# A mixture-of-experts stage with one loop body for every block of rows

## The chip, the cores and the metric

The kernel runs on one core of one Trainium2 chip. The metric is the device time of one execution in microseconds (us). The core has a matrix engine (PE, its weight loads shown as PEld), a vector engine (DVE), an activation engine (ACT), a general engine (POOL) and a queue engine (SP), which issues most of the loads. Each engine has its own sequencer, which runs register instructions, tests, branches and waits on semaphores and hands the rest to the engine; the trace marks what a sequencer does itself with a q (PEldq for PE's).

## The reference, cut to what matters

Two transformer blocks follow each other on 256 tokens of width 1024. All of the first, and the token mixer of the second, stay as they are. What is concerned is the end of the second block: a mixture of 32 experts, of which each token takes two, and the layer norm behind it.

```python
x = layer_norm(alpha * x + (1.0 + gt1) * y, ln_g[l, 0], ln_b[l, 0])
h = x * (1.0 + sc2) + sh2
y = hier_moe(h, w_route_grp[l], w_route_exp[l], w_gate[l], w_up[l], w_down[l])
x = layer_norm(alpha * x + (1.0 + gt2) * y, ln_g[l, 1], ln_b[l, 1])
# hier_moe: the best of 4 groups, the best 2 of its 8 experts, their gates; for each expert
# e, over the rows xb of the tokens that chose it:
hb = jax.nn.silu(xb @ w_gate[e]) * (xb @ w_up[e])      # 1024 -> 512
yb = (hb @ w_down[e]) * gate                           # 512 -> 1024, added to its token's row
```

With 256 tokens and two experts each, an expert has 16 rows on average.

## The kernel before

**How an expert is worked.** Rows are taken in blocks of SLOTS = 32. With the ranks of the tokens in each expert known (`rank`, `count_i`), DVE makes a 0/1 matrix `sel` for a block (L2156); PE multiplies it with the tokens (`gather`, L1160), so that the four column groups of 32 of PE's array each hold a quarter of the rows' width; ACT copies that out (L1576), PE turns it (L1170), and DVE scales and shifts it into `xsel` (L2174, L2176). `gate_up` (L1207) is 32 products in column groups, ACT takes the silu (L1590), DVE the product (L2190), PE turns it (L1213), ACT copies it (L1596), and `down` (L1224) is 16 products. The result stands in four quarters on four groups of partitions. ACT copies two quarters (L1601) and DVE multiplies two (L2199) and then the copied ones (L2201), so that the block's 32 rows stand side by side in `y3`.

**How outputs are placed.** `y3` and the weighted selection `selg3` hold the rows of three experts. Once in three experts PE turns the selection (L1177) and adds the rows to their tokens with four products of 512 columns (`place`, L1187), in PSUM banks 0 to 3, which hold the sum over all experts.

**Blocks beyond the first.** An expert with more than 32 rows runs the further blocks first, in a loop over the blocks 1 to 7 with a test in it (L1267, L1268; L1609 on ACT, L2209 on DVE). This body (`pe_more`) gathers, turns, works, and places one block, one step behind the other. An expert with 32 rows or fewer jumps over the loop (L1266). The first block of every expert (`pe_first_block`) gathers the next expert's rows while it runs. Of the 32 experts two have more than 32 rows and at most 64, so there are 34 blocks.

**Order and loads.** Two experts are written out (PEELED), and the others are a loop of ten turns with three expert bodies (NSLOT = 3 buffers of weights). In the third of these (`parted`) PE does the gate half, then the gather, then the up half, because the gate's load may land before the up's. Each expert has three loads of 2048 KB on SP's queue (L484). SP loads the expert that is three further on into a buffer when PE has finished with it: gate and up when `gate_up_free` says so, which PE raises at the first gather or turn behind `gate_up`, and down when `expert_done` does, which PE raises in a drain behind each expert (L1271).

**The end.** After the last expert PE turns the last selection and places the last rows one bank after the other (L1292); DVE takes the statistics of a bank as it is ready (L2235), centres (L2242) and finishes (L2248) each of the two tiles of 128 tokens, ACT takes the statistics of the second tile, and SP stores a tile at a time (L522).

**The begin.** Between the last products of the mixer and the routing, `keep_warm` (L1072) runs products whose results are not used.

Of the kernel before, what the change touches and what calls it, by code (L numbers as in the profile page):

```python
# [104 lines left out]
def build_program(nc, I, out):  # L105

    ctx = ExitStack()
    with ctx:
# [14 lines left out]
        small = sb("small", [P, 418])  # L123
# [127 lines left out]
        eps, rooted = small[:, 416:417], small[:, 417:418]  # L251
# [81 lines left out]
        last_sums, last_squares = unit(8, 0, D), unit(8, D)  # L333
# [9 lines left out]
        xsel = [unit(1, T * i, T * (i + 1)).rearrange("p (k s) -> p k s", k=KD) for i in range(NSLOT)]  # L343
        sel = [unit(1, 768 + 64 * i, 832 + 64 * i).rearrange("p (j s) -> p j s", j=NT) for i in range(NSLOT)]
        xsel_over = unit(5, 704, 704 + T).rearrange("p (k s) -> p k s", k=KD)
# [5 lines left out]
        selg3, selg_over = (unit(3, 512 + T * i, 512 + T * (i + 1)).rearrange("p (j c) -> p j c", j=NT) for i in range(2))  # L351
        y3, y_over = unit(4, 0, D), unit(4, D)
# [16 lines left out]
        gt_row2 = unit(3, 1024)  # L369
# [31 lines left out]
        def after(step_name, n):  # L401
# [21 lines left out]
            "mixed_ready", "gt_done", "gt_ready", "ln_gb_loaded", "x4_ready", "x4_added", "yhalf_copied")  # L423
        sem("route_loaded", "route_scaled", "route_summed", "route_row_ready", "wo_done", "res_ready", "res_turned", "rT_ready", "stats_ready", "xhat_ready", "logits_done", "exps_in", "exps_ready", "chosen_ready", "ranks_done",
            "tables_ready", "gate_up0_loaded", "gate_up1_loaded", "gate_up2_loaded", "downs0_loaded", "downs1_loaded", "downs2_loaded", "parted_up_loaded", "gate_up_free", "expert_done", "sel_ready", "xs_done", "xs_ready",
            "gate_up_done", "gate_act", "h_ready", "h_turned", "hT_ready", "down2_done", "yexp_ready", "placed", "selg_turned", "selgT_ready", "xs_scaled", "experts_summed", "x5_ready", "xrows_ready", "xs_turned", "selg_ready", "ada_rows_ready", "ada_turned")
# [4 lines left out]
        def _(sp):  # L431
# [73 lines left out]
            def load_expert(e, s, done):  # L505
                sp.wait_ge(S["gate_up_free"], done)
                load_matrix(e, s, 0)
                load_matrix(e, s, 1)
                sp.wait_ge(S["expert_done"], done)
                load_matrix(e, s, 2)  # L510

            with sp.Fori(1, NE // NSLOT) as i:
                for s in range(NSLOT):
                    load_expert(i * NSLOT + s, s, i * NSLOT + s - 2)
            for e in range(NE - PEELED, NE):
                load_expert(e, e % NSLOT, e - 2)
# [3 lines left out]
            for j in range(NT):  # L520
                sp.wait_ge(S["x5_ready"], j + 1)
                sp.dma_start(out.rearrange("b (j p) d -> p (b j) d", p=P)[:, j, :], x[:, j, :]).then_inc(S["stored"], 16)  # L522
            sp.wait_ge(S["stored"], 32)

        @block.tensor
        def _(pe):
# [599 lines left out]
            keep_warm(12, 3)  # L1126
# [3 lines left out]
            for k in range(KD):  # L1130
                m = pe.matmul(ps[:, 6 + k // 4, (k % 4) * P:(k % 4 + 1) * P], mod[:, 40 + k:41 + k].broadcast_to([P, P]), ident, start=True, stop=True)
            m.then_inc(S["gt_done"], 1)
            def clear(banks):

                for b in banks:
                    pe.matmul(ps[:, b, :], ident, y3[:, 0:HALF], start=True, stop=False, skip_group_check=True)

            pe.wait_ge(S["yexp_ready"], 1)
# [9 lines left out]
            blocks, gathers, places = (pe.alloc_register(n) for n in ("pe_blocks", "pe_gathers", "pe_places"))  # L1148
            for r in (blocks, gathers, places):
                pe.reg_mov(r, 0)  # L1150

            def gather(s, again=False, frees=None):

                before = pe.snap(gathers)
                if again:
                    pe.wait_ge(S["xs_ready"], before)
                pe.wait_ge(S["sel_ready"], before + 1)
                for j in range(NT):
                    for q in range(4):
                        m = pe.matmul(ps[q * SLOTS:(q + 1) * SLOTS, 4, 0:T], sel[s][:, j, :], x[:, j, q * T:(q + 1) * T], start=(j == 0), stop=(j == 1))  # L1160
                        if frees is not None and j == 0 and q == 0:
                            m.then_inc(frees, 1)
                m.then_inc(S["xs_done"], 1)
                pe.reg_add(gathers, gathers, 1)

            def turn_gathered():

                pe.wait_ge(S["xrows_ready"], pe.snap(gathers))
# [4 lines left out]
            def turn_selection(src, selected):  # L1173

                pe.wait_ge(S["selg_ready"], selected)
                for j in range(NT):
                    m = pe.transpose(ps[:, 6, j * P:(j + 1) * P], src[:, j, :], ident)  # L1177
                m.then_inc(S["selg_turned"], 1)

            def place(rows, n):  # L1180

                turned = pe.snap(places) + 1
                pe.wait_ge(S["yexp_ready"], n * 4 + 3)
                pe.wait_ge(S["selgT_ready"], turned)
                for j in range(NT):
                    for half in range(2):
                        m = pe.matmul(ps[:, 2 * j + half, :], selgT[:, j * P:(j + 1) * P], rows[:, half * HALF:(half + 1) * HALF],  # L1187
                                      start=False, stop=False, skip_group_check=True)
                m.then_inc(S["placed"], 1)
                pe.reg_add(places, places, 1)  # L1190
# [6 lines left out]
            def gate_up(s, n, rows, parted=None, between=None):  # L1197

                pe.wait_ge(S["xs_ready"], n)
                for quarters in ((0, 1), (2, 3)) if parted is not None else ((0, 1, 2, 3),):  # L1200
                    if parted is not None and quarters[0] == 2:
                        between()
                        up_loaded(s, parted)
                    for k in range(KD):
                        for q in quarters:
                            w = (gate_w, up2_w)[q // 2][s].rearrange("p (k c) -> p k c", k=KD)[:, k, (q % 2) * T:(q % 2 + 1) * T]
                            m = pe.matmul(ps[q * SLOTS:(q + 1) * SLOTS, 5, 0:T], rows[:, k, :], w, start=(k == 0), stop=(k == KD - 1))  # L1207
                    m.then_inc(S["gate_up_done"], 2 if parted is None else 1)

            def turn_hidden(n, frees=None):  # L1210
                pe.wait_ge(S["h_ready"], n + 1)
                for t in range(2):
                    m = pe.transpose(ps[:, 5, T + t * P:T + (t + 1) * P], hrows[:, t * P:(t + 1) * P], ident)  # L1213
                    if frees is not None and t == 0:
                        m.then_inc(frees, 1)
                m.then_inc(S["h_turned"], 1)

            def down(s, n):
                dw = down2_w[s].rearrange("p (k c) -> p k c", k=4)
                pe.wait_ge(S["yexp_ready"], n * 4 + 3)  # L1220
# [8 lines left out]
            def pe_first_block(s, uses, group_start, parted):  # L1229

                n, gathered = pe.snap(blocks), pe.snap(gathers)
                if parted:
                    gate_up(s, gathered, xsel[s], uses, lambda: gather((s + 1) % NSLOT))
                    turn_hidden(n, frees=S["gate_up_free"])
                else:
                    gate_up(s, gathered, xsel[s])
# [1154 lines left out]
```

## Time and profile before

| | |
|---|---|
| median of 3 runs | 1298.68 us (1296.22 to 1298.76) |
| the profiled execution | 1302.08 us |
| its span, first to last instruction | 1300.3 us |
| mean granted clock of PE | 0.965 of full speed |
| PE busy | 1151.0 us (89%) |
| DVE / ACT / POOL busy | 484.0 / 245.7 / 236.7 us |
| read from memory | 332.22 MB |

The expert stage is the last third of the span: its first `gate_up` begins at 829 us, its last `down` ends at 1287 us. A row of a timeline is the start in us, the busy time in us, the engine, line and operation, the tiles and shapes, the number of records, and in brackets how long the engine was idle before and what ended that. Each product of 32-bit numbers leaves two matmul records, so 64 records are 32 products. In brackets, "issue" means that the engine waited for nothing that the profile shows, and its sequencer was busy with something else. A row of one line's instructions has the shortest, median and longest duration in ns, and then the first and last start in us. PEclk is the clock that PE was granted: 1.0 is 2.4 GHz, 0.5 is 1.2 GHz.

### The profile page before, as it was taken

What the parts mean: (1) busy time and instruction counts of PE and PEld (TensorE: products, weight loads), DVE (VectorE), ACT (ScalarE), POOL (GpSimd) and SP (SyncE); (2) the same over time, 40 slices, a digit from 0 to 9 for tenths busy, and PEclk for the clock granted to TensorE, in tenths of its full rate; (3) what the DMA queues carried; (4) which work ended last, traced back from release to release, by engine and by line L of the source; (5) the groups of instructions that cost most, each with busy time, mean ns of one, the idle gap of its engine ahead of it and who ended that gap; (6) DMA issues with size and microseconds to landing.
All of it is one profiled execution on the core that took longest, in us unless ns stands there. A gap on an engine that the chain in (4) does not pass through costs nothing.

```text
span 1300.3 us, 22619 instructions
## 1 busy us (share of the span) xinstructions
PE 1151.0 (89%) x8992; PEld 804.4 (62%) x8993; DVE 484.0 (37%) x1089; ACT 245.7 (19%) x564; POOL 236.7 (18%) x160
## 2 busy tenths in 40 slices
PE   7999989998999999999998999777888667788776
PEld 5646489998448878888868885533444333444432
DVE  2203155567662614342564312422332212333224
ACT  1302023332001211064111101211111101111112
POOL 0460056888770000000102000300000000000000
PEclk9899999999999999999998999989999878999888
DMA  9337737653437454432443095699999999599996
GB/s 341 130 129 299 284 131 291 244 208 129 143 133 238 130 194 171 152 130 83 112 130 130 1 369 217 227 373 401 429 430 428 428 427 428 242 429 429 429 428 252
DMA packets 88169, 334.86 MB, mean 258 GB/s; under 512 B 24353, under 2 KB 25505, under 8 KB 72882
## 3 DMA queue, kind: packets, MB, share of 16 engines
q1 hardware_dynamic: 71488, 331.83, 65.2%
q10 hardware_dynamic: 16626, 2.24, 1.1%
q8 instruction: 41, 0.67, 0.2%
q14 instruction: 14, 0.11, 0.0%
HBM read 332.22 MB, written 1.84 MB: 257 GB/s over the span
## 4 chain that ended last, share of the span: by engine, by line
PE 73%; DMA 16%; DVE 5%; issue 4%; ACT 1%; POOL 0%; SPq 0%; DVEq 0%
PE ps L539 18%; PE ps L1207 10%; PE ps L708 8%; DMA main<-in_w_up 8%; DMA main<-in_w_gate 5%; PE ps L777 5%; PE ps L549 4%; PE ps L594 4%; PE ps L1224 3%; PE ps L1093 2%; DMA main<-in_l_ffn_w_up 2%; PE ps L1187 2%; PE ps L1160 1%; PE ps L970 1%; DMA main<-in_l_gla_w_out 1%
## 5 line engine op out<-in xcount | busy, mean ns | idle before, releaser
L1207 PE MATMUL ps<-main 128*32 128x256 f32 x2176 | 182.2, 423 | 77.9 <-issue 39.5
L539 PE MATMUL ps<-main 128*128 128x256 f32 x1088 | 239.4, 382 | 0.0
L539 PEld LDWEIGHTS ps<-main 128*128 128x128 f32 x1088 | 207.5, 191 | 32.7 <-issue 4.6
L1207 PEld LDWEIGHTS ps<-main 128*32 128x32 f32 x2176 | 93.2, 121 | 165.0 <-issue 114.6
L708 PE MATMUL ps<-main 128*128 128x128 f32 x1232 | 140.5, 276 | 4.5 <-DMA main<-in_l_ffn_w_up 2.0
L708 PEld LDWEIGHTS ps<-main 128*128 128x128 f32 x1232 | 138.5, 192 | 6.5 <-issue 3.5
L2190 DVE TENSOR_TENSOR main<-main,ps 64x256 f32<-64x256 f32 x34 | 14.4, 423 | 203.0 <-ACT main L1590 127.6
L777 PE MATMUL ps<-main 128*128 128x512 f32 x154 | 68.2, 605 | 3.6 <-DVE main L1773 3.6
L1224 PE MATMUL ps<-main 128*32 128x256 f32 x1088 | 65.8, 381 | 4.9 <-ACT main L1596 3.5
L1902 DVE SCALAR_TENSOR_TENSOR main<-ps,cols,main 128x255 f32<-128x255 f32 (+2 forms) x72 | 33.0, 480 | 69.7 <-ACT main L1451 68.0
L549 PE MATMUL ps<-main 128*128 128x512 f32 x128 | 55.6, 594 | 0.7 <-DVE main L1985 0.6
L777 PEld LDWEIGHTS ps<-main 128*128 128x128 f32 x154 | 29.6, 194 | 41.4 <-issue 36.4
L1160 PE MATMUL ps<-main 128*32 128x256 f32 x560 | 42.5, 389 | 12.8 <-DMA main<-in_w_up 8.3
L1590 ACT ACTIVATE main<-ps 64x256 f32<-64x256 f32 x34 | 12.8, 375 | 214.9 <-PE ps L1207 214.9
L1224 PEld LDWEIGHTS ps<-main 128*32 128x32 f32 x1088 | 36.2, 109 | 25.4 <-issue 11.6
L2309 POOL TENSOR_TENSOR main<-main,consts 128x2048 f32<-128x2048 f32 x1 | 4.5, 4532 | 246.4 <-DVE main L1982 246.4
L594 PE MATMUL ps<-main 128*128 128x512 f32 x112 | 48.2, 592 | 0.0
L2281 POOL TENSOR_TENSOR main<-main 128x512 f32<-128x512 f32 x22 | 28.4, 1293 | 108.3 <-DVE main L1653 76.4
L1187 PE MATMUL ps<-main 128*128 128x512 f32 x96 | 43.4, 595 | 2.8 <-DVE main L2201 2.8
L1601 ACT ACTIVATE main<-ps 32x256 f32<-32x256 f32 x68 | 25.4, 373 | 104.8 <-PE ps L1224 104.0
L2199 DVE TENSOR_TENSOR main<-ps,main 32x256 f32<-32x256 f32 x68 | 28.8, 423 | 43.5 <-PE ps L1224 42.4
L1788 DVE TENSOR_TENSOR ps<-main,ps 128x128 f32<-128x128 f32 x88 | 25.9, 296 | 45.9 <-PE ps L708 37.7
(386 smaller groups left out, 1421.9 us busy)
## 6 DMA issues: line engine op xcount, KB each, us to landing
main<-in_w_up SPq DMA_DIRECT2D x32, 2048.0 KB, 23.6
main<-in_w_gate SPq DMA_DIRECT2D x32, 2048.0 KB, 19.1
main<-in_w_down SPq DMA_DIRECT2D x32, 2048.0 KB, 26.5
main<-in_w_in SPq DMA_DIRECT2D x15, 2048.0 KB, 7.9
main<-in_w_ada SPq DMA_DIRECT2D x12, 2048.0 KB, 9.9
main<-in_l_ffn_w_up SPq DMA_DIRECT2D x22, 1024.0 KB, 4.8
main<-in_l_gla_w_in SPq DMA_DIRECT2D x6, 2048.0 KB, 17.6
main<-in_l_ffn_w_down SPq DMA_DIRECT2D x11, 1024.0 KB, 5.1
```

The lines of the kernel that those rows point to most:

```text
L539: m = pe.matmul(ps[:, banks[m4 // 2], (m4 % 2) * T:(m4 % 2) * T + T], chunk8(n)[:, k, m4 * P:(m4 + 1) * P], act[:, k, :], start=(k == 0), ...
L549: m = pe.matmul(ps[:, banks[j], :], act[:, k, j * P:(j + 1) * P], chunk8(n)[:, k, :], start=(k == 0), stop=(k == KD - 1))
L594: m = pe.matmul(ps[:, b, :], left[:, k, :], right[:, k, :], start=(start and k == 0), stop=(stop and k == 3), skip_group_check=True)
L708: m = pe.matmul(ps[:, b, 0:P], left[:, k, :], right[:, k, :], start=(first and k == 0), stop=(k == 3), skip_group_check=True)
L777: m = pe.matmul(ps[:, PART_BANK[name], :], left, right, start=(p == 0), stop=(p == NPAIR - 1))
L1160: m = pe.matmul(ps[q * SLOTS:(q + 1) * SLOTS, 4, 0:T], sel[s][:, j, :], x[:, j, q * T:(q + 1) * T], start=(j == 0), stop=(j == 1))
L1187: m = pe.matmul(ps[:, 2 * j + half, :], selgT[:, j * P:(j + 1) * P], rows[:, half * HALF:(half + 1) * HALF], start=False, stop=False, skip ...
L1207: m = pe.matmul(ps[q * SLOTS:(q + 1) * SLOTS, 5, 0:T], rows[:, k, :], w, start=(k == 0), stop=(k == KD - 1))
L1224: m = pe.matmul(ps[q * SLOTS:(q + 1) * SLOTS, 7, 0:T], hidT[:, kt % 2, (kt // 2) * SLOTS:(kt // 2 + 1) * SLOTS], dw[:, kt, q * T:(q + 1) * ...
L1902: m = dve.scalar_tensor_tensor(out=dnT[:, n, gap:], in0=ps[:, b, (n % 2) * T:(n % 2 + 1) * T - gap], scalar=col("dn_conv")[:, tap * 24 + n ...
L2199: dve.tensor_tensor(dst[a:a + SLOTS, part], ps[rows, 7, 0:T], gt_row2[rows, part], ALU.mult).then_inc(S["yexp_ready"], 1)
L2281: pool.tensor_tensor(t[:, 0], w[:, 0:4, 1, :], w[:, 4:8, 1, :], ALU.add).then_inc(made("up_tables"), 1)
```

## The change

**One body.** Each expert now runs a loop over the eight possible blocks (0 to 7) with a test in it, on PE, DVE and ACT, and the counts are raised to at least 1. There is no second body for further blocks. On ACT and DVE the 32 experts are one loop; PE keeps two written out and three in a loop.

**Next block gathered meanwhile.** Inside each block PE gathers the block that follows, which DVE selects by arithmetic on registers: the next block of the same expert if there is one, else the first block of the next expert.

**Row groups place outputs.** DVE scales all four quarters of `down`'s result in one instruction (`y_quarters`). The weighted selection is made four times side by side, and `place` is eight products, each of one group of 32 partitions: 32 rows by 128 columns by 256, a quarter into its own bank. It runs in every block, for the block before.

**Loads counted by blocks.** SP loads the count of the expert that used the buffer, adds its blocks to a register, and waits for `gate_up_done` and `down2_done`. The drain and the two semaphores are gone.

**Begin and end.** `keep_warm` goes from 12 to 4, the row of gates from 8 products of 128 columns to 8 of 32. After the last placement DVE takes the statistics of the first tile by quarters while ACT sums the halves of the second tile, and DVE finishes and SP stores by halves.

```diff
+            sp.wait_ge(S["tables_ready"], 2)
...
-            def load_expert(e, s, done):
-                sp.wait_ge(S["gate_up_free"], done)
+            def load_expert(e, s):
+                count = sp.value_load(count_i[0:1, bass.ds(e - NSLOT, 1)], min_val=1, max_val=T)
+                sp.reg_add(done, done, (count + SLOTS - 1) >> 5)
+                blocks = sp.snap(done)
+                sp.wait_ge(S["gate_up_done"], blocks * 2)
                 load_matrix(e, s, 0)
                 load_matrix(e, s, 1)
-                sp.wait_ge(S["expert_done"], done)
+                sp.wait_ge(S["down2_done"], blocks)
                 load_matrix(e, s, 2)
...
-            keep_warm(12, 3)
+            keep_warm(4, 3)
...
+            def place(n, last=False):
+                pe.wait_ge(S["y_scaled"], n + 1)
+                pe.wait_ge(S["selgT_ready"], n + 1)
                 for j in range(NT):
+                    for q in range(4):
+                        rows = slice(q * SLOTS, (q + 1) * SLOTS)
+                        m = pe.matmul(ps[:, q, j * T:(j + 1) * T], selgT[rows, j * P:(j + 1) * P], y_quarters[rows, :],
+                                      start=False, stop=last, skip_group_check=True)
...
+            def pe_block(s, uses, parted):
                 n = pe.snap(blocks)
...
+                pe.wait_ge(S["xs_ready"], n + 1)
+                gate_up(s, (0, 1) if parted else (0, 1, 2, 3))
+                gather(n + 1)
+                if parted:
+                    up_loaded(s, uses)
+                    gate_up(s, (2, 3))
+                turn_hidden(n)
+                place(n)
+                turn_selection(n)
+                turn_gathered(n + 1)
+                pe.wait_ge(S[f"downs{s}_loaded"], uses * 16)
+                down(s, n)
+
+            def pe_expert(e, s, uses, parted=False):
+                count = pe.value_load(count_i[0:1, bass.ds(e, 1)], min_val=1, max_val=T)
+                with pe.Fori(0, T // SLOTS) as b:
+                    with pe.If(count > b * SLOTS):
+                        pe_block(s, uses, parted)
...
-                with pe.If(count > SLOTS):
-                    with pe.Fori(1, T // SLOTS) as b:
-                        with pe.If(count > b * SLOTS):
-                            pe_more(s, uses)
-                pe_first_block(s, uses, group_start, parted)
-                pe.drain().then_inc(S["expert_done"], 1)
...
+            place(pe.snap(blocks), last=True)
...
+            with act.Fori(0, NE) as e:
+                count = act.value_load(count_i[0:1, bass.ds(e, 1)], min_val=1, max_val=T)
+                with act.Fori(0, T // SLOTS) as b:
+                    with act.If(count > b * SLOTS):
+                        act_block()
...
                 dve.wait_ge(S["down2_done"], n + 1)
-                dve.wait_ge(S["placed"], used)
-                for q in range(2, 4):
...
+                dve.tensor_tensor(y_quarters, ps[:, 7, 0:T], gt_quarters, ALU.mult).then_inc(S["y_scaled"], 1)
...
+            dve.wait_ge(S["experts_summed"], 1)
+            for h in (1, 0):
+                if h == 0:
+                    dve.wait_ge(S["sums_copied"], 1)
+                for q in range(2 * h, 2 * h + 2):
+                    m = dve.bn_stats(out=last_parts[:, q, :], in_=ps[:, q, 0:T])
```

The first place is PE in the second expert body of the loop, from `gate_up` to `down`, before the change:

```order
L1207 MATMUL ps<-main 32x256 x32
L1154 ISA
L1160 MATMUL ps<-main 32x256 x8
L1164 ISA
L1213 MATMUL ps<-consts,main 128x128 x2
L1170 MATMUL ps<-consts,main 128x128 x2
L1244 REGISTER_ALU
L1220 ISA
L1224 MATMUL ps<-main 32x256 x16
L1227 REGISTER_ALU
```

The same body after the change, with its own line numbers: L1213 is `gate_up`, L1174 `gather`, L1219 `turn_hidden`, L1198 `place`, L1188 and L1181 the turns of the selection and of the gathered rows, L1227 `down`:

```order
L1213 MATMUL ps<-main 32x256 x32
L1171 REGISTER_ALU
L1174 MATMUL ps<-main 32x256 x8
L1219 MATMUL ps<-consts,main 128x128 x2
L1198 MATMUL ps<-main 128x256 x8
L1188 MATMUL ps<-consts,main 128x128 x2
L1181 MATMUL ps<-consts,main 128x128 x2
L1248 REGISTER_ALU
L1227 MATMUL ps<-main 32x256 x16
L1230 REGISTER_ALU
```

Placement and the turn of the selection moved into every body, between the hidden rows' turn and `down`.

The second place is PE between the `down` of an expert and the `gate_up` of the next, where an expert's further blocks are tested for (the drain is not among the rows). Before the change:

```order
L1227 REGISTER_ALU
L1262 ISA
L1262 TENSOR_LOAD main
L1262 ISA x2
L1266 COMPARE_AND_BRANCH
L1267 UNCONDITIONAL_BRANCH
L1267 ISA
L1268 COMPARE_AND_BRANCH
L1249 ISA
```

After the change, from the register addition behind `down` to the first register instruction of the next body:

```order
L1230 REGISTER_ALU
L1254 UNCONDITIONAL_BRANCH
L1253 REGISTER_ALU
L1253 COMPARE_AND_BRANCH
L1252 ISA
L1252 TENSOR_LOAD main
L1252 ISA x2
L1253 UNCONDITIONAL_BRANCH
L1253 ISA
L1254 COMPARE_AND_BRANCH
L1234 ISA
```

The loop's step and its closing test (L1253) now stand behind every expert's last product, ahead of the load of the next count; the test in the loop (L1254) leads past the whole body to that step. Before, one test (L1266) led past the loop.

## Rows read from the trace of the kernel before

**Rows 1.** The page: memory traffic in 40 slices, and the loads of one matrix.

```profile
GB/s 341 130 129 299 284 131 291 244 208 129 143 133 238 130 194 171 152 130 83 112 130 130 1 369 217 227 373 401 429 430 428 428 427 428 242 429 429 429 428 252
...
main<-in_w_up SPq DMA_DIRECT2D x32, 2048.0 KB, 23.6
```

**Rows 2.** Stretches of 30 us: busy us by engine, PEclk, DMA share, GB/s.

```profile
1100.00:1130.00 30.00, 24.21 (x276) 12.52 (x270) 6.54 (x18) 4.32 (x12) 0.00 (x0) 0.94 0.55 225
```

**Rows 3.** Timeline of PE, three experts in a row at 1120 to 1160 us.

```profile
1123.59 3.43 PE L1207 MATMUL ps<-main 128*32 128x256 f32 x30 [1.29 <-issue]
...
1131.68 0.44 PE L1213 MATMUL ps<-consts,main 128*128 128x128 f32 x2 [0.53 <-DVE main L2190]
...
1136.35 3.66 PE L1207 MATMUL ps<-main 128*32 128x256 f32 x64 [1.84 <-issue]
...
1148.65 3.66 PE L1207 MATMUL ps<-main 128*32 128x256 f32 x64 [1.39 <-issue]
1152.12 1.05 PE L1160 MATMUL ps<-main 128*32 128x256 f32 x16
1153.36 0.44 PE L1213 MATMUL ps<-consts,main 128*128 128x128 f32 x2 [0.19 <-DVE main L2190]
1153.67 0.44 PE L1170 MATMUL ps<-consts,main 128*128 128x128 f32 x2
1154.26 1.93 PE L1224 MATMUL ps<-main 128*32 128x256 f32 x32
1157.47 2.78 PE L1207 MATMUL ps<-main 128*32 128x256 f32 x24 [1.28 <-issue]
```

**Rows 4.** PE's sequencer behind a `place`, with the loop over further blocks.

```profile
L1190 PEldq ALU_OP  x1: 32/32/32, 1076.1 to 1076.1; - x1
...
L1267 PEldq ALU_OP  x7: 32/36/36, 1076.2 to 1080.7; - x7
L1267 PEldq COMPARE_BRANCH  x7: 86/218/219, 1076.3 to 1080.8; - x7
...
L1231 PEldq FUSED_REGOPS  x1: 38/38/38, 1081.0 to 1081.0; - x1
```

**Rows 5.** PE's sequencer behind the `down` that begins at 1154.26 us.

```profile
L1227 PEldq ALU_OP  x1: 36/36/36, 1154.7 to 1154.7; - x1
```

**Rows 6.** The loop over further blocks on DVE's and ACT's sequencers.

```profile
L2209 DVEq ALU_OP  x7: 40/40/40, 1075.4 to 1078.6; - x7
...
L1609 ACTq ALU_OP  x7: 35/35/35, 1074.8 to 1077.5; - x7
```

**Rows 7.** Products of 64 rows: in two row groups (L841), in one (L642).

```profile
427.79 2.00 PE L841 MATMUL ps<-main 64*128 64x256 f32 x16 [0.49 <-DVE main L1868]
...
113.02 1.99 PE L642 MATMUL ps<-main 64*128 64x256 f32 x8
```

**Rows 8.** Timeline of PE, `gate_up` of the first three experts.

```profile
829.42 3.66 PE L1207 MATMUL ps<-main 128*32 128x256 f32 x64 [0.32 <-DVE main L2176]
...
844.25 5.25 PE L1207 MATMUL ps<-main 128*32 128x256 f32 x64 [5.18 <-issue]
...
861.03 5.40 PE L1207 MATMUL ps<-main 128*32 128x256 f32 x64 [5.52 <-issue]
```

**Rows 9.** The stretch inside the second of these, columns as in rows 2.

```profile
844.30:847.30 3.00, 3.00 (x32) 1.40 (x36) 0.00 (x0) 0.00 (x0) 0.00 (x0) 0.50 1.00 426
```

**Rows 10.** Timelines of the end: PE and DVE.

```profile
1284.66 1.93 PE L1224 MATMUL ps<-main 128*32 128x256 f32 x32 [0.24 <-ACT main L1596]
...
1289.54 0.70 DVE L2235 BATCH_NORM_STATS2 main<-ps 128x6 f32<-128x512 f32 x1 [1.29 <-PE ps L1292]
```

**Rows 11.** Timeline of PE and ACT ahead of the routing.

```profile
816.13 2.79 PE L1072 MATMUL ps<-consts 128*128 128x64 f32 x24
816.33 0.60 ACT L1558 ACTIVATE main<-ps 128x512 f32<-128x512 f32 x1 [5.08 <-PE ps L1101]
...
818.76 1.93 PE L1108 MATMUL ps<-main 128*128 128x36 f32 x16
```

More of the change, by code:

```diff
@@ L1146, in _, with gather, turn_gathered @@
             pe.wait_ge(S["tables_ready"], 2)
[L1148 to L1157, printed above, removed]
+            blocks = pe.alloc_register("pe_blocks")
+            pe.reg_mov(blocks, 0)
+            def gather(n):
+                pe.wait_ge(S["sel_ready"], n + 1)
                 for j in range(NT):
                     for q in range(4):
-                        m = pe.matmul(ps[q * SLOTS:(q + 1) * SLOTS, 4, 0:T], sel[s][:, j, :], x[:, j, q * T:(q + 1) * T], start=(j == 0), stop=(j == 1))
-                        if frees is not None and j == 0 and q == 0:
-                            m.then_inc(frees, 1)
+                        m = pe.matmul(ps[q * SLOTS:(q + 1) * SLOTS, 4, 0:T], sel[:, j, :], x[:, j, q * T:(q + 1) * T], start=(j == 0), stop=(j == 1))
                 m.then_inc(S["xs_done"], 1)
-                pe.reg_add(gathers, gathers, 1)
-            def turn_gathered():
-                pe.wait_ge(S["xrows_ready"], pe.snap(gathers))
+            def turn_gathered(n):
+                pe.wait_ge(S["xrows_ready"], n + 1)
                 for t in range(2):
@@ L1195, in up_loaded, with gate_up, turn_hidden @@
                     pe.wait_ge(matrix_loaded(s, 1), uses * 16)
[L1197 to L1210, printed above, removed]
+            def gate_up(s, quarters):
+                for k in range(KD):
+                    for q in quarters:
+                        w = (gate_w, up2_w)[q // 2][s].rearrange("p (k c) -> p k c", k=KD)[:, k, (q % 2) * T:(q % 2 + 1) * T]
+                        m = pe.matmul(ps[q * SLOTS:(q + 1) * SLOTS, 5, 0:T], xsel[:, k, :], w, start=(k == 0), stop=(k == KD - 1))
+                m.then_inc(S["gate_up_done"], 2 if len(quarters) == 4 else 1)
+            def turn_hidden(n):
                 pe.wait_ge(S["h_ready"], n + 1)
@@ L1598, in act_block @@
-                act.wait_ge(S["down2_done"], n + 1)
-                act.wait_ge(S["placed"], used)
-                for q in range(2):
-                    act.activation(dst[a:a + SLOTS, q * T:(q + 1) * T], ps[q * SLOTS:(q + 1) * SLOTS, 7, 0:T], ACT.Copy).then_inc(S["yhalf_copied"], 1)
-                if more:
-                    copy_selection()
-                act.reg_add(blocks, blocks, 1)
-            def act_expert(e, row, group_start):
-                count = act.value_load(count_i[0:1, bass.ds(e, 1)], min_val=0, max_val=T)
-                with act.If(count > SLOTS):
-                    with act.Fori(1, T // SLOTS) as b:
-                        with act.If(count > b * SLOTS):
-                            act_block(y_over, 0, more=True)
-                act_block(y3, row * SLOTS, group_start)
@@ new lines, in _ @@
+            root_table()
+            act.wait_ge(S["experts_summed"], 1)
+            for h in range(2):
+                if h == 1:
+                    act.wait_ge(S["last_half_read"], 1)
+                act.activation(by_quarter(sums[:, h * HALF:(h + 1) * HALF], 2), summed(1, 2 * h, 2), ACT.Identity, accum_out=lsum[:, h:h + 1]).then_inc(S["sums_copied"], 1)
+            act.wait_ge(S["norm_var"], 3)
+            act.activation(rstd[:, 0:1], moments[:, 0, 1:2], ACT.Sqrt, bias=ln_eps).then_inc(S["root_taken"], 1)
@@ L2142, in _, with rank_slots @@
             dve.wait_ge(S["tables_ready"], 2)
[L2143 to L2149 removed]
+            blocks = dve.alloc_register("dve_blocks")
+            dve.reg_mov(blocks, 0)
+            def rank_slots(e, first):
+                slots = consts[:, bass.ds(CONSTS["slot"][0] + first, SLOTS)]
```

292 lines of the change are left out of this document (105 added, 187 removed).

## The prediction, as it went on record

> **What bounds the kernel now.** I read the page's traffic by slices first, then the stretches of the expert stage, then the timeline of PE, and last the single instructions of PE's sequencer, because the change adds a loop and a loop is run there.
>
> In the expert stage the loads are the bound. The traffic stands at 427 to 430 GB/s in ten of the last twelve slices, and an expert has three loads of 2048 KB, 6.29 MB [rows 1]; at 429 GB/s that is 14.7 us, and 44.0 us for three experts. Only once does the traffic break: between 1100 and 1130 us it is 225 GB/s [rows 2], and 30 x (1 - 225/429) = 14.3 us of loading are lost. There PE runs the two experts with a second block, frees no buffer, and the queue runs dry. Otherwise PE needs less than the loads: the three experts from 1123.59 to 1157.47 us take 33.9 us with nothing holding PE up [rows 3]. The reader should hold two numbers side by side: 44.0 us of loads and 33.9 us of PE for three experts. The slack is 10.1 us, 3.4 us an expert. A change to PE's work is hidden up to there, and shows in full beyond it.
>
> **The change part by part.**
>
> *The empty turns of the loop.* Every expert now runs eight turns, and in 30 of the 32 seven of them only test and jump. Such turns are in the trace [rows 4]: in the loop over further blocks the step L1267 starts seven times between 1076.2 and 1080.7 us, so an empty turn takes 0.75 us, with taken branches of 218 ns in it. From the register addition behind the block's last product (1076.1) to the first instruction past the loop (1081.0) it is 4.9 us with six empty turns; with seven it is 5.65 us. Before, an expert with one block jumped past all this with one test.
>
> *How much of it is hidden.* The sequencer runs ahead of the array: it reaches L1227, behind `down`, at 1154.7 us [rows 5], 0.45 us after `down` began at 1154.26, while `down` lasts 1.93 [rows 3]. The drain stood there before and held it; it goes, so 1.5 us of the turns lie under `down`. What then remains is the count's load, a test and the first instructions of the body. The idle time of 1.28 to 1.39 us ahead of a `gate_up` [rows 3] is made of these; I take 1.4. So from the start of a `down` to the next `gate_up` it is 0.45 + 5.65 + 1.4 = 7.5 us, and PE idles for 7.5 - 1.93 = 5.6 us where it idled 1.3. Queued behind the loop are the array's next products and nothing of the other engines: their own empty turns are shorter, 0.53 us on DVE and 0.45 on ACT [rows 6].
>
> *The body.* From `gate_up` to the turn of the hidden rows: 1148.65 to 1153.36, 4.7 us, the gather lying under the wait for ACT and DVE; in the parted body 1123.59 to 1131.68, 8.1 us [rows 3]. From there to `down`: three pairs of turns, 0.31 us each (1153.36 to 1153.67), and `place`. That form is not in the trace (32 rows, 128 columns). Its bounds are 1.0 us if the four row groups run side by side, as the gather's eight products of the same length do in column groups (1.05 us, rows 3), and 3.4 us one after the other. Two rows speak for the first [rows 7]: products that alternate between two row groups leave 16 records in 2.00 us, products in one row group 8 in 1.99. I take 1.0, so 1.9 us to `down`. Once in three experts the old placement goes, which about pays for it.
>
> *Three experts at full clock*: two bodies of 7.5 + 4.7 + 1.9 = 14.1, a parted one of 17.5, and 0.5 for the outer loop's end (1.84 against 1.3 idle, rows 3): 46.2 us. That is already over the 44.0 us of the loads, so PE becomes the bound.
>
> *The clock.* After an idle time of 5.18 and of 5.52 us the 64 records of `gate_up` took 5.25 and 5.40 us [rows 8] against 3.66 after 1.39 [rows 3]: the granted clock was 0.50 there, 1.2 GHz [rows 9]. With 5.6 us of idle time ahead of every `gate_up` I expect that each time, 1.7 us an expert, and 51.2 us for three.
>
> *The sum of the stage.* Ten turns of 51.2 are 512. The two experts ahead are 2 x 15.8 = 31.6. A second block finds PE busy (one turn lies under `down`): 4.7 + 1.9 + 1.9 + 0.1, less the empty turn that it replaces, 7.9, twice: 15.8. The first `gate_up` has no such idle time ahead, -7.3. Together 552 us. Before, from the first `gate_up` (829.42, rows 8) to the end of the last `down` (1284.66 + 1.93, rows 10) it was 457.2. That is +95. The 14.3 us of lost loading are won back and are worth nothing, since the loads no longer bound.
>
> *Loads, selection, scaling.* SP's load of a count and its addition lie far ahead of need: with PE the bound, a buffer is filled in 14.7 us and used two experts (some 30 us) later. DVE's one scaling in place of three, ACT's two copies less and the selection by registers run beside PE. They cost or give nothing as long as PE idles for its loop; without that cover the scaling would give about 1 us where placement waits for it.
>
> *Begin.* 24 records of `keep_warm` take 2.79 us, eight would take 0.9 and end at 817.1, just behind ACT's copy for which the routing waits (816.33 + 0.60); the routing began at 818.76 [rows 11]. -1.7 us.
>
> *End.* The last placement now stands behind seven empty turns and the end of the loops: 0.45 + 5.65 + 0.4 = 6.5 us after `down` begins, 4.6 after it ends, and 1.0 for itself, so the statistics begin 5.6 us after `down`, against 1289.54 - 1286.59 = 2.95 [rows 10]. Four statistics of 256 columns lie between 0.35 and 0.70 us each (the row of 512 columns); some +0.2 in all, and the halved last store some -0.4. +2.5 us.
>
> *Total* against the profiled execution: 1302.1 + 95 - 1.7 + 2.5 = 1397.9. This execution lies 3.4 us over the median of 1298.68, so the forecast is 1394 us.
>
> **Rivals.**
>
> *The turns cost less and the loads stay the bound: faster.* In general three experts take 3E + 29.3 us at full clock, where E is the time of the loop behind a block (5.65 above, about 0.4 + 0.75 a turn). With the clock lost each time, PE falls under 44.0 us when E is under 3.2, that is when a turn costs under 0.40 us. ACT's turns come near (0.45), PE's do not (0.75), which speaks against it; that a wait for the loads would return some of the time when PE is only just slower speaks for it. Then the loads never pause: -14.3, up to -6.3 from the slices at 373 and 401 GB/s [rows 1], -1.7, and +1 for a placement in the last block: 1280.8 - 3.4 = 1277 us.
>
> The Trainium skill ("Advanced Engine Details and Errata", section "Control Flow Timing") gives a compare-and-branch as about 108 ns. By that figure a turn with two of them and two register instructions would be about 0.29 us (an estimate from the page), E 2.4, three experts 36.5 us, and this rival would come true. The trace disagrees: 218 ns for a taken one on PE, and 0.75 us for the turn.
>
> *The clock stays up.* If idle times of 5.6 us between bodies of 8 us do not lower it, the stage is 10 x 46.2 + 28.2 + 15.8 - 5.6 = 500, +43 instead of +95: 1343 us. Against it: both idle times of this length [rows 8] were followed by a slow `gate_up`.
>
> *The row groups run one after the other*: 2.4 us more in each of 34 blocks, 82 us, 1476 us. Against it: [rows 7].
>
> **How the numbers follow.** Forecast 0.70, its own range 1374 to 1414 (0.3 us on the idle time and 0.3 on the slow clock in each of 32 experts, +-20). Clock stays up 0.11. Faster 0.12. Row groups in series 0.03. Between, with PE only just slower than the loads: 0.04, of which half within 0.2% (2.6 us, which is about what a measurement of this kernel can tell from no change). So faster 0.12, same 0.02, slower 0.86. The range from 1338 to 1414 holds the forecast and the clock's rival.
>
> **What would show it.** Right: seven pairs of branches on PE's sequencer behind every `down`, some 0.75 us apart; 5 to 6 us of idle time ("issue") ahead of nearly every `gate_up`, which then takes over 5 us at half the granted clock; traffic around 370 GB/s in the whole stage instead of 429; a placement of about 1 us. Wrong: traffic at 429 GB/s to the end with PE waiting for loads, or placement of over 3 us.

## The result, and the profile after

The changed kernel takes 1420.8 us (median of 4 runs, 1420.48 to 1426.91) against 1297.5 us for the kernel before (4 runs on the same chip): a ratio of 1.096, 95% interval 1.0928 to 1.0993. It is 9.6% slower. The profiled execution took 1420.62 us, its span is 1418.8 us, and the mean granted clock fell from 0.965 to 0.922. The forecast was 1394 us, the range 1338 to 1414: the direction and the mechanism came as written, but the clock's loss was sized too small, and the time lies 27 us over the forecast and 7 us over the range.

The page after, granted clock and traffic in 40 slices (of 35.5 us each):

```profile
PEclk9999999999999999999999997887888888888887
GB/s 325 107 170 391 152 208 294 209 148 140 113 250 121 203 175 121 119 76 149 133 31 390 202 300 388 343 326 378 327 327 375 258 282 349 329 376 328 328 166 30
```

The slices at 427 to 430 GB/s of [rows 1] are gone; in the expert stage (from 819 us on, the last 17 slices) none is over 388. The loads are no longer the bound. The costliest group of PE in the expert stage, of after (busy us, mean ns of one, then idle time ahead and what ended it):

```profile
L1213 PE MATMUL ps<-main 128*32 128x256 f32 x2176 | 239.9, 525 | 160.2 <-issue 160.0 <-DVE main L2130 0.2
```

L1213 is `gate_up`. Ahead of it PE idles for 160 us in all, and "issue" says that no engine and no transfer was waited for. The timeline of PE, three experts of after:

```profile
1003.79 1.93 PE L1227 MATMUL ps<-main 128*32 128x256 f32 x32
1011.57 6.38 PE L1213 MATMUL ps<-main 128*32 128x256 f32 x64 [5.84 <-issue]
1017.78 1.04 PE L1174 MATMUL ps<-main 128*32 128x256 f32 x16
1019.02 0.44 PE L1219 MATMUL ps<-consts,main 128*128 128x128 f32 x2 [0.20 <-DVE main L2139]
1019.39 1.15 PE L1198 MATMUL ps<-main 32*128 32x256 f32 x16
...
1021.05 1.93 PE L1227 MATMUL ps<-main 128*32 128x256 f32 x32
1028.43 6.48 PE L1213 MATMUL ps<-main 128*32 128x256 f32 x64 [5.45 <-issue]
...
1045.42 6.30 PE L1213 MATMUL ps<-main 128*32 128x256 f32 x30 [5.48 <-issue]
...
1066.16 6.39 PE L1213 MATMUL ps<-main 128*32 128x256 f32 x64 [5.81 <-issue]
```

Beside [rows 3] the reader should see three things: 5.4 to 5.8 us of idle time where there were 1.3 to 1.8, a `gate_up` of 6.4 to 6.5 us where it took 3.66 (in the parted body, with 30 records, 6.30 where it took 3.43), and a placement (L1198) of 1.15 us. From 1011.57 to 1066.16 three experts take 54.6 us; they took 33.9 of PE and 44.0 of loads. What PE's sequencer does in the idle time ahead of 1011.57, in after (times of one in ns, least, median, most, then the first and last start in us):

```profile
L1230 PEldq ALU_OP  x1: 32/32/32, 1004.3 to 1004.3; - x1
...
L1253 PEldq ALU_OP  x8: 32/36/36, 1004.4 to 1009.6; - x8
L1253 PEldq COMPARE_BRANCH  x8: 86/218/219, 1004.5 to 1009.7; - x8
```

The addition behind `down` comes at 1004.3 us, 0.5 us after `down` began, and then eight steps of the loop lie between 1004.4 and 1009.6, 0.74 us apart: the empty turns of [rows 4], now behind every expert. Stretches of after (columns as in [rows 2]):

```profile
1008.00:1011.00 3.00, 0.00 (x0) 0.00 (x0) 0.00 (x0) 1.28 (x1) 0.00 (x0) 0.88 1.01 431
1011.60:1014.60 3.00, 3.00 (x32) 1.44 (x36) 0.39 (x2) 0.00 (x0) 0.00 (x0) 0.50 1.02 437
1014.60:1017.60 3.00, 3.00 (x40) 1.48 (x36) 0.00 (x0) 0.00 (x0) 0.00 (x0) 0.58 1.02 437
```

The granted clock falls at the end of the idle time, is 0.50 (1.2 GHz) in the first three microseconds of `gate_up` and 0.58 in the next three. In the stretch of before it was 0.50 in three [rows 9] and 0.95 in the next 2.2 (847.3 to 849.5).

### The profile page after: what moved, and what is told of

Same layout as the page of the kernel before. It is cut to its first block, busy times and chain, and to the rows that moved or that the text cites. A ratio compares the mean times of both kernels' runs of the same rounds, so it can differ in the third digit from the quotient of the medians.

```text
span 1418.8 us, 26457 instructions
## 1 busy us (share of the span) xinstructions
PE 1192.8 (84%) x9482; PEld 821.8 (58%) x9483; DVE 452.4 (32%) x1026; ACT 270.6 (19%) x550; POOL 235.5 (17%) x159
## 4 chain that ended last, share of the span: by engine, by line
PE 78%; issue 13%; DVE 4%; DMA 3%; ACT 1%; DVEq 0%; SPq 0%
PE ps L555 17%; PE ps L1213 17%; PE ps L724 8%; PE ps L793 5%; PE ps L1227 4%; PE ps L565 4%; PE ps L610 3%; PE ps L1198 3%; PE ps L1109 2%; DMA main<-in_l_ffn_w_up 2%; PE ps L696 1%; PE ps L1219 1%; DVE main L2139 1%; PE ps L986 1%; PE ps L1188 1%
## 5 line engine op out<-in xcount | busy, mean ns | idle before, releaser
L1213 PE MATMUL ps<-main 128*32 128x256 f32 x2176 | 239.9, 525 | 160.2 <-issue 160.0
L1213 PEld LDWEIGHTS ps<-main 128*32 128x32 f32 x2176 | 111.2, 149 | 285.5 <-issue 260.9
L555 PEld LDWEIGHTS ps<-main 128*128 128x128 f32 x1088 | 206.0, 190 | 31.4 <-issue 3.8
L724 PEld LDWEIGHTS ps<-main 128*128 128x128 f32 x1232 | 138.5, 192 | 7.6 <-issue 4.0
L793 PE MATMUL ps<-main 128*128 128x512 f32 x154 | 68.0, 604 | 3.5 <-DVE main L1728 3.5
L2110 DVE TENSOR_SCALAR main<-consts,main 128x32 f32 (+1 forms) x70 | 14.2, 248 | 172.0 <-issue 171.9
L1227 PE MATMUL ps<-main 128*32 128x256 f32 x1088 | 65.8, 382 | 0.0
L1563 ACT ACTIVATE main<-ps 64x256 f32<-64x256 f32 x34 | 12.8, 375 | 266.6 <-PE ps L1213 266.6
L565 PE MATMUL ps<-main 128*128 128x512 f32 x128 | 55.6, 594 | 0.8 <-DVE main L1940 0.6
L793 PEld LDWEIGHTS ps<-main 128*128 128x128 f32 x154 | 29.7, 194 | 41.0 <-issue 36.2
L610 PE MATMUL ps<-main 128*128 128x512 f32 x112 | 48.2, 592 | 0.0
L1227 PEld LDWEIGHTS ps<-main 128*32 128x32 f32 x1088 | 31.9, 109 | 23.2 <-issue 5.7
L1198 PE MATMUL ps<-main 32*128 32x256 f32 x560 | 41.0, 408 | 4.6 <-issue 4.6
L1706 DVE SCALAR_TENSOR_TENSOR main<-ps,cols,main 128x255 f32<-128x255 f32 (+1 forms) x88 | 38.4, 478 | 12.2 <-ACT main L1355 9.1
L565 PEld LDWEIGHTS ps<-main 128*128 128x128 f32 x128 | 24.1, 190 | 30.4 <-issue 29.2
```

The lines of the kernel that those rows point to most:

```text
L555: m = pe.matmul(ps[:, banks[m4 // 2], (m4 % 2) * T:(m4 % 2) * T + T], chunk8(n)[:, k, m4 * P:(m4 + 1) * P], act[:, k, :], start=(k == 0), ...
L565: m = pe.matmul(ps[:, banks[j], :], act[:, k, j * P:(j + 1) * P], chunk8(n)[:, k, :], start=(k == 0), stop=(k == KD - 1))
L610: m = pe.matmul(ps[:, b, :], left[:, k, :], right[:, k, :], start=(start and k == 0), stop=(stop and k == 3), skip_group_check=True)
L724: m = pe.matmul(ps[:, b, 0:P], left[:, k, :], right[:, k, :], start=(first and k == 0), stop=(k == 3), skip_group_check=True)
L793: m = pe.matmul(ps[:, PART_BANK[name], :], left, right, start=(p == 0), stop=(p == NPAIR - 1))
L1198: m = pe.matmul(ps[:, q, j * T:(j + 1) * T], selgT[rows, j * P:(j + 1) * P], y_quarters[rows, :], start=False, stop=last, skip_group_check ...
```

## Experiments

Each kernel ran beside the kernel before on the same chip; ratios are to it, with the 95% interval.

**Exact turns.** On PE, ACT and DVE the loop runs as often as the expert has blocks, and the test inside goes (PE's lines are shown).

```diff
-                with pe.Fori(0, T // SLOTS) as b:
-                    with pe.If(count > b * SLOTS):
-                        pe_block(s, uses, parted)
+                with pe.Fori(0, ((count + SLOTS - 1) >> 5).with_bounds(min_val=1, max_val=T // SLOTS)):
+                    pe_block(s, uses, parted)
```

> The changed kernel, but each engine's loop over an expert's blocks ends at the expert's own number of blocks, so that no empty turn is run; everything else stays. Theory A (the empty turns on PE's sequencer make the idle time of 5.45 us ahead of each gate_up, and that idle time costs the clock): idle ahead of gate_up falls to about 1 us where PE doesn't wait for loads, gate_up takes 3.66 us, three experts take some 31 us of PE, the loads are the bound again at 429 GB/s with no break at the two experts of two blocks, and the time is 1277 us (1268 to 1288), faster than the kernel before. Rival B (the longer body, with a placement in row groups in every block and the gather inside, makes PE the bound by itself): three experts still take over 46 us and the time stays over 1335 us. Rival C (loads counted by blocks come late): PE waits for loads longer than before, traffic under 429 GB/s, time about 1300 us or more.

Measured: 1272.8 us (5 runs), ratio 0.9801 (0.9771 to 0.9831). Its traffic, its `gate_up` group and PE's timeline:

```profile
GB/s 345 137 132 301 296 134 258 242 229 163 111 170 228 98 220 163 133 144 122 76 158 166 1 229 314 165 417 428 428 429 429 428 429 429 429 429 427 429 429 246
```

```profile
L1213 PE MATMUL ps<-main 128*32 128x256 f32 x2176 | 188.8, 442 | 76.5 <-DMA main<-in_w_up 74.5 <-DMA main<-in_w_gate 1.1 <-issue 0.6
```

```profile
1000.47 6.13 PE L1213 MATMUL ps<-main 128*32 128x256 f32 x64 [6.63 <-DMA main<-in_w_up]
...
1044.52 1.08 PE L1213 MATMUL ps<-main 128*32 128x256 f32 x8 [6.63 <-DMA main<-in_w_up]
```

"Issue" went from 160.0 us to 0.6, and PE waits for loads instead. Twelve slices stand at 427 to 429 GB/s with no break, and three experts take 44.0 us (1000.47 to 1044.52), the time of their loads. The clock is lost here too: the `gate_up` at 1000.47 takes 6.13 us at a granted clock of 0.50 in its first three microseconds, behind 6.63 us of waiting. Here it costs nothing, because the loads never pause. So the loop's empty turns, and nothing else of the change, made it slower; without them the rest of the change is faster than before by about 2%. Which part of it gives the 2% no run took apart. This is the rival that the prediction priced at 1277 us, under its own condition.

**Four turns and six turns.** No expert of these data has more than two blocks, so a shorter loop on PE, ACT and DVE does the same work; it is a dose of the same thing (PE's line of the four turns is shown).

```diff
-                with pe.Fori(0, T // SLOTS) as b:
+                with pe.Fori(0, 4) as b:
```

> The changed kernel with four turns an expert in place of eight, on all three engines: three empty turns (no expert here has more than two blocks). Theory A: idle ahead of gate_up is 5.45 - 4 x 0.75 = 2.45 us; if the clock holds through that, three experts take 37 us of PE, the loads bound, and the time is 1280 us (1270 to 1292); if the clock is lost even then (2.8 us an expert), three experts take 46 us and the time is about 1340. Rival B: over 1335 us whatever the turns.

> The changed kernel with six turns an expert in place of eight (no expert of these data has more than two blocks). The turns behind a block take 0.4 + 5 x 0.75 = 4.15 us, PE's idle time ahead of gate_up is 3.95 us. If the clock is lost behind that too (2.85 us each time), only the turns go: 1420.8 - 31 x 1.5 = 1374. If it stays up, three experts take 3 x 4.15 + 29.3 = 41.8 us, under the 44.0 of the loads, and the time is that of the loads again: 1275 to 1290.

Measured: four turns 1280.9 us, ratio 0.9864 (0.9817 to 0.9912); six turns 1349.7 us, 1.0407 (1.0371 to 1.0443). From eight to six the time falls by 71 us, and from six to four by 69, where the loads stop it. The six turns lie between their two expectations (1374, and 1275 to 1290), so neither came true. Two `gate_up` of this run, from the same body in two successive passes of PE's loop:

```profile
1006.31 6.61 PE L1213 MATMUL ps<-main 128*32 128x256 f32 x64 [3.92 <-issue]
...
1054.07 4.93 PE L1213 MATMUL ps<-main 128*32 128x256 f32 x64 [3.92 <-issue]
```

The idle time is the 3.95 us expected, and the clock is lost behind it too, but not by one amount: the same 64 records, behind the same 3.92 us, took 6.61 us and 4.93, against 3.66. What differs is when the clock comes back: in the first it is 0.50 and 0.51 in the stretches from 1006.4 to 1009.4 and to 1012.4 us, in the second 0.57 from 1054.1 to 1057.1 and 1.00 from there to 1059. With four turns (2.4 to 2.9 us idle) it is 5.35 us or 3.66, and the longer idle time is not always the dearer one: at 1011.80 us it is 3.66 behind 2.82, at 1022.96 us 5.35 behind 2.48.

```profile
971.30 5.35 PE L1213 MATMUL ps<-main 128*32 128x256 f32 x64 [2.85 <-issue]
...
984.11 3.66 PE L1213 MATMUL ps<-main 128*32 128x256 f32 x64 [2.45 <-issue]
```

**Products behind `down`.** The first try to measure the clock by itself: ten products that nothing reads, so that PE works while its sequencer turns.

```diff
                 m.then_inc(S["down2_done"], 1)
+                for _ in range(10):
+                    pe.matmul(ps[:, 5, T:2 * T], ident, zeros[:, 0:T], start=True, stop=True, skip_group_check=True)
                 pe.reg_add(blocks, blocks, 1)
```

> The changed kernel with all its empty turns, and ten products of 256 columns behind each down whose results nothing uses: they are queued ahead of the turns, and keep PE's array busy for some 4.3 us while its sequencer runs the turns. Theory A, the part on the clock: gate_up is back at 3.66 us, the turns still take their time, and the time falls by 31 x 2.8 = 87 us to 1334 us (1322 to 1348), though PE does more. If the slow gate_up had another cause (the loads, the longer body), it stays at 6.3 us and the time at 1420 us or more.

Measured: 1463.4 us, ratio 1.127 (1.1219 to 1.132), slower than the changed kernel. The expectation missed; by its words the result would speak for another cause than the clock, but the timeline shows that the edit did not do what it was for. PE's timeline of this run, and its sequencer's addition behind the products:

```profile
1012.60 1.93 PE L1227 MATMUL ps<-main 128*32 128x256 f32 x32
1014.46 4.58 PE L1231 MATMUL ps<-main,consts 128*128 128x256 f32 x20
1022.31 6.42 PE L1213 MATMUL ps<-main 128*32 128x256 f32 x64 [3.27 <-issue]
```

```profile
L1232 PEldq ALU_OP  x1: 32/32/32, 1015.0 to 1015.0; - x1
```

The sequencer came to the addition 2.4 us after `down` began, where it had come after 0.5: the products queued ahead of it held it up. The turns began some 1.9 us later, 3.3 us of idle time were left (2.9 in the other two bodies), and the clock was lost: `gate_up` took 4.9 to 6.5 us in most experts. The edit had lengthened what it should have covered, so it tells nothing of the clock's price.

**Products inside the turns.** The same question with the products between the sequencer's own steps: one, and two, at the end of every turn.

```diff
                 with pe.Fori(0, T // SLOTS) as b:
                     with pe.If(count > b * SLOTS):
                         pe_block(s, uses, parted)
+                    pe.matmul(ps[:, 5, T:2 * T], ident, zeros[:, 0:T], start=True, stop=True, skip_group_check=True)
```

> The changed kernel with one more product of 256 columns (0.46 us at the full clock, two records) at the end of every one of PE's eight turns, so that TensorE works between the turns; the products go to a place that nothing reads. Theory (the missing 27 us are clock: a gate_up behind an idle time of 5.5 us loses 2.85 us, not 1.7): gate_up takes 3.7 us again, 31 x 2.85 = 88 us come back, and the product's issue costs 0.05 to 0.2 us a turn, 12 to 50 us: 1345 to 1385. Rival (gate_up is slow for another reason, such as code or data that comes late behind the loop): gate_up stays at 6.4 us and the issue is added: 1433 to 1470.

> The same with two such products a turn, 0.92 us of work at the full clock for a turn of 0.75 us, so that TensorE has no idle time left; nothing reads them. Theory: gate_up at 3.7 us; eight turns take at least 7.4 us from the end of down, where they left 5.5 us idle, so 31 x (7.4 - 5.5 - 2.85) = -30 us, 1390, and up to 1420 if the full queue holds the sequencer up as in the run with ten products behind down. Rival: gate_up stays at 6.4 us: 1480 and more.

Measured: one product 1353.1 us, ratio 1.0431 (1.0388 to 1.0473); two products 1394.5 us, 1.0727 (1.0693 to 1.076). Both as the theory had it. With one product, PE's timeline, its `gate_up` group and two stretches:

```profile
1002.09 1.93 PE L1227 MATMUL ps<-main 128*32 128x256 f32 x32
1003.96 4.79 PE L1256 MATMUL ps<-main,consts 128*128 128x256 f32 x16
1009.66 3.66 PE L1213 MATMUL ps<-main 128*32 128x256 f32 x64 [0.91 <-issue]
```

```profile
L1213 PE MATMUL ps<-main 128*32 128x256 f32 x2176 | 162.2, 384 | 29.5 <-issue 29.3 <-DVE main L2131 0.3
```

```profile
1004.00:1009.00 5.00, 4.52 (x20) 2.58 (x16) 0.42 (x1) 1.28 (x1) 0.00 (x0) 1.00 1.01 433
1009.80:1013.00 3.20, 3.20 (x64) 1.99 (x62) 0.39 (x2) 0.00 (x0) 0.00 (x0) 1.00 1.00 425
```

From `down` to `gate_up` it is 7.57 us (1002.09 to 1009.66), in the changed kernel 7.4 to 7.8: the turns take what they took. But `gate_up` is back at 3.66 us, all its 2176 records at a mean of 384 ns in place of 525, and the granted clock is 1.00. One of the 34 is an exception: at 1041.97 us, behind 1.27 us of idle time, it took 5.34 us with a granted clock of 0.50 in its first three microseconds, and no run says why. Three experts of this run take 46.6 us (`gate_up` at 948.69 and at 995.35), which is what the prediction had at full clock, 46.2. Added work that nobody uses made the kernel 68 us faster. With two products PE is never idle there and is held by them: `gate_up` starts at 1010.87, 9.0 us behind `down` (1001.90), and takes 3.66, as everywhere in this run.

**The loop in the old kernel.** The old kernel with its loop over further blocks entered by every expert, on PE, ACT and DVE (PE's line is shown); its body and order stay.

```diff
-                with pe.If(count > SLOTS):
+                with pe.If(count > 0):
```

> The kernel before, with the test that leads past the loop over further blocks true for every expert with rows, on PE, ACT and DVE: it runs the seven turns 1 to 7 for every expert, empty ones nearly always. Nothing else is changed. Theory A: the turns stand behind the drain and none of them is hidden, so idle ahead of gate_up is 1.3 + 5.6 = 6.9 us and the clock is lost, three experts take 33.9 + 3 x (5.6 + 2.8) = 59 us, and the time is 1440 us (1415 to 1465). Rival B: the turns are cheap, PE's slack of 3.4 us an expert takes most of them, and the time stays under 1310 us.

Measured: 1470.9 us, ratio 1.1327 (1.1274 to 1.1381), 6 us over the upper end. Its `gate_up`:

```profile
L1207 PE MATMUL ps<-main 128*32 128x256 f32 x2176 | 234.5, 520 | 208.7 <-issue 206.8 <-DVE main L2176 2.0
```

Seven empty turns alone turn the old kernel from load-bound to issue-bound, 207 us of it. The idle times are longer than in the changed kernel (6.4 to 6.9 us); the drain that the change removes still stands behind `down` there, and no run took it away alone.

**Exact turns on PE alone.** PE's loop is that of the exact turns above; ACT and DVE keep eight turns, seven of them empty.

> PE runs one turn for each block of the expert, ACT and DVE keep their eight turns with seven of them empty. Theory (only PE's turns stand in the way; the 3.7 us of DVE's and 3.2 of ACT's lie beside PE's next gate_up): as with exact turns on all three, 1271 to 1278. Rival (DVE's turns come behind its scaling of y and hold the next block's copies up, 3.7 us an expert): three experts 33.9 + 3 x 3.7 = 45.0 us or more against 44.0 of loads: 1285 to 1310.

Measured: 1291.4 us, ratio 0.9943 (0.9924 to 0.9962). The rival's mechanism and its time came true, not the theory. Its gather (L1174), DVE's timeline and DVE's loop:

```profile
L1174 PE MATMUL ps<-main 128*32 128x256 f32 x560 | 43.6, 435 | 81.2 <-DVE main L2109 81.1
```

```profile
1024.49 0.42 DVE L2142 TENSOR_TENSOR main<-ps,main 128x256 f32<-128x256 f32 x1 [1.01 <-PE ps L1227]
1030.38 0.39 DVE L2109 TENSOR_SCALAR main<-consts,main 128x32 f32 x2 [5.47 <-issue]
```

```profile
L2158 DVEq ALU_OP  x8: 40/40/40, 1024.6 to 1028.3; - x8
```

Behind the scaling of y (1024.49) DVE turns from 1024.6 to 1028.3, and only then writes the selection of the next block (L2109), which PE's gather awaits for 2.3 to 2.9 us in nearly every block. Three experts take 41.2 us (the rival had 45.0 or more). That is under the 44.0 of their loads, and still PE ended last: in stretches of 1250 to 1270 us, first exact turns on all three engines, then on PE alone:

```profile
1250.00:1270.00 20.00, 9.41 (x122) 5.21 (x114) 9.96 (x21) 6.12 (x14) 0.00 (x0) 0.87 0.40 159
```

```profile
1250.00:1270.00 20.00, 14.23 (x180) 7.64 (x174) 3.25 (x11) 4.36 (x7) 0.00 (x0) 0.91 0.51 213
```

In the first the last `down` ends at 1258.8 us, some 4 us behind the last load; in the second at 1278.0, some 18 us behind it (of the bytes that landed after 1230 us, 10.7 MB without the last store take 25 us at 428 GB/s, to 1255, and in the second 12.8 MB take 30, to 1260). An estimate that fits: three experts are loaded before the stage begins, so 32 experts of PE stand against 29 of loading. 29 x 14.7 = 426 us over 32 experts is 40.0 us for three, and the two second blocks, which are left out in this, bring it lower still. From there on PE decides, not from 44.0. No run was made to test the estimate.

## Why the prediction was right in direction and short in size

**The bound, and the turns: right.** An empty turn of 0.75 us was foretold and is 0.74; 0.45 us from the start of `down` to the addition, measured 0.5; idle time of 5.6 us, and 0.5 more at a group's end, measured 5.45 to 5.48 and 5.81 to 5.84. Exact turns take all of it away. The branches have the 218 ns of [rows 4] again. The Trainium skill ("Advanced Engine Details and Errata", "Control Flow Timing") gives about 108 ns for a compare-and-branch. By the prediction's estimate from it the loads would have stayed the bound; the runs bear out the row, not the page.

**The body: right.** The placement of 32 rows had bounds of 1.0 and 3.4 us, and 1.0 was taken by [rows 7]; it takes 1.15. From the turn of the hidden rows to `down` it is 2.03 us (1.9 foretold). The row groups run side by side.

**The clock: the step that failed, by its size.** The step reads "With 5.6 us of idle time ahead of every `gate_up` I expect that each time, 1.7 us an expert, and 51.2 us for three." "Each time" is right: 29 of the 34 `gate_up` began behind 4.7 to 5.9 us of idle time, and all of them took 5.6 to 6.5 us (in the parted body the gate half alone). The price is not 1.7 us but 2.72, 2.82 and 2.87 in three rows of after's timeline above (6.38 and 6.48 against 3.66, 6.30 against 3.43), 8.4 us for three experts: 46.2 + 8.4 = 54.6, which is the time measured. So the terms at full clock were right in their sum, and the run with a product in each turn shows 46.6. The 1.7 came from two rows [rows 8] behind the two experts that are written out, where two more products (L1281) follow `down`, and [rows 9] covered only three microseconds of one of them; the rest of that `gate_up` ran near full clock (0.95), and I took that as the rule. The same trace of before held a row of the size that came, behind a wait for loads:

```profile
1015.83 6.49 PE L1207 MATMUL ps<-main 128*32 128x256 f32 x64 [8.00 <-DMA main<-in_w_up]
```

That is 2.83 us over 3.66. It gave an outer bound too, as an estimate from the two levels of the clock: a `gate_up` wholly at half the clock takes 7.3 us, 3.66 more, or 57.2 us for three. With it as the end of the range, the range would have reached some 60 us further and held the result.

**The sum.** Against the profiled 1397.9 us the run is 22.7 over. The stage took 582.4 us (819.23 to 1401.66) where 552 was foretold: ten turns at +3.4 are 34, and 3.6 come back, mostly from the first turn, which took 51.5, and the two second blocks, which took 14.3 together instead of 15.8. The beginning and the end of after, on PE and DVE:

```profile
819.23 3.66 PE L1213 MATMUL ps<-main 128*32 128x256 f32 x64 [0.18 <-DVE main L2130]
...
1399.73 1.93 PE L1227 MATMUL ps<-main 128*32 128x256 f32 x32
1406.23 2.09 PE L1198 MATMUL ps<-main 32*128 32x256 f32 x16 [4.57 <-issue]
1408.38 1.48 DVE L2167 BATCH_NORM_STATS2 main<-ps 128x6 f32<-128x256 f32 x4 [6.23 <-PE ps L1198]
```

The first `gate_up` comes 10.2 us earlier than in [rows 8], where 1.7 was foretold. Not all of that is the change's: in the seven other runs with the same code there it comes between 819.0 and 827.6 us. Part of it goes with the granted clock from 700 to 760 us, in code that the change leaves alone: it was 1.00 in the three runs that come at 819.0 to 820.8 (after is one), 0.94 in the five at 823.3 to 827.6, and 0.91 in before. Why it differs there was not tried. For the forecast these 8.5 us are luck: without them the run would be 31 us over, not 22.7. At the end +3.4 us instead of +2.5: the idle time is the 4.6 us foretold, but the last placement runs at the low clock (0.51), 2.09 us. No row stood behind the -0.4 us for the halved last store; from the first statistics to the end it is 10.4 us, and it was 10.8. Together 30.4 - 8.5 + 0.9 = 22.8.

**Rivals.** "Faster" had the right condition, a short loop, and nearly the right time (1277 foretold, 1272.8 and 1280.9 measured with one and with four turns). "The clock stays up" was priced at 1343; with the clock held up by products it is 1353. "The row groups one after the other" is refuted by the 1.15 us.

**DVE's and ACT's turns.** The prediction put behind PE's loop "nothing of the other engines", because their empty turns are shorter. In the changed kernel that holds: 160.0 of the 160.2 us ahead of `gate_up` are "issue". What it hid was only found by taking PE's turns away: by the ratios, DVE's and ACT's cost 1.4%, some 18 us, once PE's are gone. Of the difference between the two profiled executions 14.6 us lie in the stage (820.8 to 1258.8 us against 825.4 to 1278.0); 4.6 us lie ahead of it, where no expert has run yet. The prediction also has no word on ACT's table: L1563 loads it 34 times, 1.28 us each, where L1590 of before loaded it once. In the changed kernel this lies in PE's idle time (ACT's 1.28 us in the row from 1008 to 1011 us are one such load); what it costs in the other runs was not measured.

**What stays open.** Why equal idle times are followed by 4.9 us in one pass of a body and by 6.6 in the next is not settled, so the size of the clock's term is measured and not explained.

## What to carry to other kernels

A loop with a fixed number of turns and a test inside costs its empty turns on every engine's sequencer: multiply the turn by all its turns and hold that against the slack of the stage, and give the loop its exact count where one can be read. Where a change opens idle time ahead of matrix work, price the clock from its outer bound (the whole next piece at half the clock) and from all slow rows of the trace, not from one or two rows of another pattern. The slack of a pipelined load is not load time less work time for each step: by the estimate above, what is loaded ahead of the stage counts for the transfers, so the engine becomes the bound earlier.

## What the runs showed of the hardware that was not expected

- Unused products (ten of them take 4.58 us) in each turn of 0.74 us kept `gate_up` at a granted clock of 1.00, all but one of 34, and the kernel with them was 68 us faster than without (1353.1 against 1420.8).
- The same idle time of 3.92 us was followed by 64 records in 6.61 us in one pass of PE's loop and in 4.93 in the next pass, in the same body.
- PE's sequencer stood 0.5 us behind the start of `down` with nothing more to issue, and 2.4 us behind it with ten more products queued (1463.4 us for the kernel): here the work put behind a step delayed the sequencer that was to hide under it.
